# A hybrid decoder layer: first channel block prepared inside the attention stage, and the channel stage's steps reordered

### What does this kernel compute?

```python
def layer(x, c):                                   # x: 8 x 4096 x 1024 float32
    sh1, sc1, g1, sh2, sc2, g2 = split(silu(c) @ w_ada + b_ada, 6)
    h = rms_norm(x, norm1_g) * (1 + sc1) + sh1
    q, kv, gate_logits, gate_b, gate_c, xin = split(h @ w_in)
    attn = nsa_mixer(...)                          # compressed, selected and window branches
    conv = gate_b * causal_dwconv3(gate_c * xin)
    mixed = concat(group_rms_norm(attn), group_rms_norm(conv))
    x = x + g1 * (mixed @ w_out)                   # this is x1
    h2 = rms_norm(x, norm2_g) * (1 + sc2) + sh2
    g_pre = causal_dwconv3(h2 @ w_ffn_gate)        # D_FF = 2816
    return x + g2 * ((silu(g_pre) * (h2 @ w_ffn_up)) @ w_ffn_down)
```

### Which lines change?

In attention: the first channel block's x1 (256 tokens) is loaded in the last S stage, squared on ACT after the last exp, normalised on POOL, transposed on PE between X5 and X6 of the tail, and modulated on DVE. Four weight chunks are loaded there as well. To make room, the K and Q loads of the window branch go two blocks ahead, and the casts of the weights are issued in the S stages alone. In the channel stage: x1 of block 1 is loaded behind chunk 7; the modulation of the following blocks moves from DVE to ACT; the four down matmuls of a chunk go to four steps instead of one; and the reads of the four down banks go to four steps instead of two.

```diff
-    for i, (kind, tb, k) in enumerate([("M", NTB - 1, 1)] + [("X", NTB - 1, i) for i in range(8)]):
+    tail = [("M", NTB - 1, 1)] + [("X", NTB - 1, i) for i in range(6)] + [("T", 0, 0), ("T", 0, 1)] + [("X", NTB - 1, i) for i in (6, 7)]
+    for i, (kind, tb, k) in enumerate(tail):
...
 # attention, ScalarE, behind the last exp
+                        E.wait_ge(s_x1f, 16)
+                        for s in range(NS):
+                            E.activation(out=xnf[:, s, :], in_=x1f0[:, s, :], func=AF.Square, accum_out=ssf[:, s:s + 1]).then_inc(s_sqf, 1)
...
 # attention, VectorE
+                                elif kind == "T":
+                                    b = src[:].bitcast(BF16).rearrange("p (f t) -> p f t", f=4)
+                                    for q in range(4):
+                                        fc = 4 * j + q
+                                        d = E.tensor_scalar(out=hTf0[:, fc, 2:TBF + 2], in0=b[:, q, :], scalar1=ab[:, 8 + fc:9 + fc], scalar2=mod[:, 8 + fc:9 + fc],
+                                                            op0=ALU.mult, op1=ALU.add)
+                                    d.then_inc(s_rel, 1)
...
 # attention, GpSimd
-                                    if kind == "W" and tb >= 1 and h % 2 == 0 or kind == "S" and tb in (1, 2, 3) and h % 2 == 0:
+                                    if kind == "S" and tb >= 1 and h % 2 == 0:
...
+                                if (tb, g) == (NTB - 1, 1):
+                                    E.wait_ge(s_sqf, NS)
+                                    E.tensor_scalar(out=rstf[:], in0=ssf[:], scalar1=1.0 / D, scalar2=EPS, op0=ALU.mult, op1=ALU.add).then_inc(*kp.up())
...
+                                    for s in range(NS):
+                                        E.tensor_scalar(out=xnf[:, s, :], in0=x1f0[:, s, :], scalar1=rstf[:, s:s + 1], scalar2=None, op0=ALU.mult).then_inc(s_xnf, 1)
...
 # attention, SyncE
+                            if tb + 2 < NTB:
+                                E.wait_ge(s_pv, unit_banks_end[at["W", tb, 7]])
+                                load_kw(tb + 2)
+                                load_qA(tb + 2)
+                            if tb == NTB:
+                                E.wait_ge(s_pv, unit_banks_end[at["W", NTB - 1, 7]])
+                                E.dma_start(out=x1f0, in_=out_d[0:TBF, :].rearrange("(s p) d -> p s d", p=128)).then_inc(s_x1f, 16)
+                                E.wait_ge(s_fc, 16 * NFF)
+                                for c in range(4):
+                                    E.dma_start(out=wcr[:, c, :], in_=wf_s[c]).then_inc(s_wfp, 16)
...
 # channel stage, down matmuls
-            def down_steps(c):
-
-                if c < 3:
-                    return [c - 3]
-                return {3: [], 4: [], 5: [0, 1], 6: [2, 3]}.get(c, [c - 3])
+            down_at = {}
+            for fb in range(NFB):
+                for c in range(NFF):
+                    for i in range(4):
+                        down_at.setdefault(fb * NFF + max(c, 1) + 3 + i, []).append((fb, c, i))
...
 # channel stage, ScalarE (was VectorE's, behind its product of steps 11 and 14)
+                    def mod_h(fb, i):
+                        E.wait_ge(s_tp, 2 * (fb - 1) + i + 1)
+                        b = ring[place["T", fb, i] % 4][:].bitcast(BF16).rearrange("p (f t) -> p f t", f=4)
+                        for f in range(4):
+                            fc = 4 * i + f
+                            d = E.activation(out=hTs[fb % 2][:, fc, 2:TBF + 2], in_=b[:, f, :], func=AF.Identity, scale=ab[:, 8 + fc:9 + fc],
+                                             bias=mod[:, 8 + fc:9 + fc])
+                        d.then_inc(s_hT, 1)
+
                     for k in range(NFB * NFF + 1):
                         fb, c = k // NFF, k % NFF
+                        if c == 11 and fb + 1 < NFB:
+                            mod_h(fb + 1, 0)
+                        if c == 14 and fb + 1 < NFB:
+                            mod_h(fb + 1, 1)
...
 # channel stage, VectorE
-                        if c in (3, 4) and fb > 0:
-                            read_down(fb - 1, 2 * c - 6)
-                            read_down(fb - 1, 2 * c - 5)
+                        if c in (3, 4, 5, 6) and fb > 0:
+                            read_down(fb - 1, c - 3)
...
 # channel stage, SyncE
-                    load(0)
-                    for c in range(NFF):
-                        E.wait_ge(s_fc, 16 * NFF)
-                        E.dma_start(out=wf[:, c, :], in_=wf_s[c]).then_inc(s_wf[c // 2], 16)
-                    load(1)
+                    for c in range(4, NFF):
+                        E.dma_start(out=wfr[:, c - 4, :], in_=wf_s[c]).then_inc(s_wf[(c - 4) // 2], 16)
+                        if c == 7:
+                            load(1)
```

More of the change, by code:

```diff
@@ L215, in build_program @@
         s_fc = sem("ffn_cast")
+        early = sb0("early", [128, 4, D])
+        wcr = sb0("wcr", [128, 4, 3072], BF16)
+        hTf0 = sb0("hTf0", [128, 8, TBF + 2], BF16)
+        ssf = sb0("ssf", [128, NS]); rstf = sb0("rstf", [128, NS])
+        x1f0 = early[:, 0:2, :]
+        xnf = early[:, 2, :].bitcast(BF16).rearrange("p (s d) -> p s d", s=NS)
         with ExitStack() as stW:
@@ L228, in build_program @@
             s_masks = sem("m_masks")
+            s_wfp = sem("m_first_wf_in")
             s_spill = [sem(f"p_spill{i}") for i in range(4)]
@@ L236, in build_program @@
                 wkv = sb("wkv", [128, 8, N_KV], BF16); wq = sb("wq", [128, 8, N_Q], BF16); wv = sb("wv", [128, 8, N_V], BF16)
-                wc = [sb(f"wc{i}", [128, 8, N_C], BF16) for i in range(4)]
+                wc = [wcr[:, i, :].rearrange("p (k n) -> p k n", k=8) for i in range(4)]
                 hT = [sb(f"hT{i}", [128, 8, TB], BF16) for i in range(2)]
@@ L255, in build_program @@
                 rs = [sb("rs0", [128, TB]), sb("rs1", [128, TB])]
-                nst = [sb(f"nst{i}", [128, TB], BF16) for i in range(4)]
+                nst = [hTf0[:].rearrange("p k t -> p (k t)")[:, i * TB:(i + 1) * TB] for i in range(4)]
                 cbias = sb("cbias", [128, 4])
@@ L696, in _ @@
                             if w is wc:
-                                E.dma_start(out=wc[i][:], in_=winc_d[i]).then_inc(s_wc[i], 16)
+                                E.dma_start(out=wc[i], in_=winc_d[i].rearrange("p (k n) -> p k n", k=8)).then_inc(s_wc[i], 16)
                             else:
@@ L833, in build_program @@
                 s_dve, s_pool = sem("m_dve_step"), sem("m_pool_step")
+                s_x1f, s_sqf, s_xnf = sem("m_first_x1_in"), sem("m_first_square"), sem("m_first_xn")
                 with nc.Block() as block:
@@ L909, in fill @@
                                     m = E.transpose(out=o[:].bitcast(BF16)[:, s * 128:(s + 1) * 128], in_=selb[i][:, s, :], identity=ident_bf[:])
+                            elif kind == "T":
+                                E.wait_ge(s_xnf, NS)
+                                b = o[:].bitcast(BF16).rearrange("p (f t) -> p f t", f=4)
+                                for q in range(4):
+                                    for s in range(NS):
+                                        m = E.transpose(out=b[:, q, s * 128:(s + 1) * 128], in_=xnf[:, s, (4 * i + q) * 128:(4 * i + q + 1) * 128], identity=ident_bf[:])
                             elif kind == "M":
@@ L946, in _ @@
                             weighted(p)
-                        for f in range(len(fills) - 9, len(fills)):
+                        for f in range(len(fills) - 11, len(fills)):
                             fill(f, 0, 8)
@@ L1039, in _ @@
                         d.then_inc(s_init, 1)
+                        E.memset(ap=hTf0[:, :, 0:2], constant=0.0)
                         E.dma_start(out=wout[:, 4:8, :], in_=wout_d[4:8].rearrange("k p n -> p k n")).then_inc(s_woc, 16)
@@ L1086, in _ @@
                                 E.tensor_tensor(out=rso[:], in0=rso[:], in1=mhalf[:], op=ALU.pow).then_inc(s_rso, 1)
+                                if (tb, g) == (NTB - 1, 1):
+                                    E.wait_ge(s_sqf, NS)
+                                    E.tensor_scalar(out=rstf[:], in0=ssf[:], scalar1=1.0 / D, scalar2=EPS, op0=ALU.mult, op1=ALU.add).then_inc(*kp.up())
+                                    E.wait_ge(s_pool, kp.n)
+                                    E.tensor_tensor(out=rstf[:], in0=rstf[:], in1=mhalf[:, 0:NS], op=ALU.pow).then_inc(*kp.up())
+                                    E.wait_ge(s_pool, kp.n)
+                                    for s in range(NS):
+                                        E.tensor_scalar(out=xnf[:, s, :], in0=x1f0[:, s, :], scalar1=rstf[:, s:s + 1], scalar2=None, op0=ALU.mult).then_inc(s_xnf, 1)
                         for c in casts:
@@ L1103, in load_ks @@
                                 E.dma_start(out=ksT[0:64, g, tb * TB:(tb + 1) * TB], in_=k_s[0][g * 64:(g + 1) * 64, tb * TB:(tb + 1) * TB]).then_inc(s_ks[tb % 2], 16)
```

(89 more changed lines are left out.)

1 line of the change is left out of this document (removed).

### What did one profiled run look like?

The page is one execution under the profiler, slowest core; times in us unless marked ns, Lnnn a source line. Parts: engine busy times, 40 slices in busy tenths (PEclk is TensorE's granted clock), DMA queues, the critical chain, the costliest instruction groups (busy, mean ns, idle before and its releaser), DMA issues. The chain is left out here.

```text
span 2533.2 us, 54775 instructions; the slowest of 8 cores (2477.9 to 2533.2 us)
## 1 busy us (share of the span) xinstructions
PE 2151.1 (85%) x18318; PEld 1404.3 (55%) x18611; DVE 1200.8 (47%) x2833; ACT 1257.3 (50%) x1942; POOL 717.3 (28%) x617
## 2 busy tenths in 40 slices
PE   6799999767686888888888638999999999999998
PEld 1344444444454555555555425666666666666665
DVE  0466756376453535242331114555555555555554
ACT  1455555345576888888888512333333333333322
POOL 4275570164342423231222211111111111111111
PEclk8899999879898999999999868999999999999999
DMA  9844643438837302020010180000000000000000
GB/s 247 147 130 110 188 113 88 86 65 141 143 94 129 102 20 83 18 83 10 27 52 27 62 311 35 35 34 35 34 35 34 35 35 35 34 34 35 35 18 34
DMA packets 65116, 190.71 MB, mean 75 GB/s; under 512 B 10856, under 2 KB 36912, under 8 KB 61952
## 3 DMA queue, kind: packets, MB, share of 16 engines
q1 hardware_dynamic: 56688, 157.34, 19.6%
q0 software_dynamic: 8160, 29.86, 8.7%
HBM read 172.99 MB, written 61.64 MB: 93 GB/s over the span
## 5 line engine op out<-in xcount | busy, mean ns | idle before, releaser
L957 ACT ACTIVATE m_PT<-m_slot 128x1024 bf16<-128x1024 f32 (+2 forms) x768 | 723.0, 975 | 219.3 <-PE m_sum L897 62.0
L1255 ACT ACTIVATE f_A<-f_ring,pv 128x256 f32<-128x256 f32 x352 | 166.4, 473 | 713.4 <-PE f_ring L1219 713.4
L1223 PE MATMUL f_ring<-f_hT,f_wf 128*128 128x256 bf16 x2816 | 368.8, 273 | 49.1 <-DVE f_act L1296 42.5
L1287 DVE SCALAR_TENSOR_TENSOR f_t<-f_ring,pv,f_A 128x256 f32<-128x256 f32 x352 | 169.9, 483 | 467.4 <-ACT f_A L1255 467.4
L1219 PE MATMUL f_ring<-f_hT,f_wf 128*128 128x258 bf16 x2816 | 373.0, 274 | 21.8 <-DVE f_act L1296 17.1
L866 PE MATMUL m_slot<-m_qS,m_ksT 128*128 128x512 bf16 (+3 forms) x1060 | 312.9, 363 | 67.5 <-ACT m_PT L957 45.0
L897 PEld LDWEIGHTS m_sum<-w_V,m_PT 128*128 128x128 bf16 x5424 | 259.8, 99 | 159.8 <-issue 46.9
L1219 PEld LDWEIGHTS f_ring<-f_hT,f_wf 128*128 128x128 bf16 x2816 | 271.5, 98 | 132.2 <-issue 40.8
L1204 PE MATMUL f_down<-f_wf,f_act 128*128 128x512 bf16 x1281 | 334.9, 380 | 6.7
L1223 PEld LDWEIGHTS f_ring<-f_hT,f_wf 128*128 128x128 bf16 x2816 | 269.9, 97 | 103.1 <-issue 65.9
L897 PE MATMUL m_sum<-w_V,m_PT 128*128 128x65 bf16 x5424 | 291.8, 196 | 40.0 <-DVE m_tmp L1003 20.2
(11 more groups left out here) (181 smaller groups left out, 2760.8 us busy)
## 6 DMA issues: line engine op xcount, KB each, us to landing
p_wr<-w_ada SPq DMA_DIRECT2D x8, 2304.0 KB, 12.1
w_ffn_scratch<-w_ffn POOLq DMA_DIRECT2D x22, 768.0 KB, 14.1
f_wf<-w_ffn_scratch SPq DMA_DIRECT2D x22, 768.0 KB, 23.8
w_early<-x SPq DMA_DIRECT2D x32, 512.0 KB, 8.3
m_xr<-x SPq DMA_DIRECT2D x32, 512.0 KB, 8.8
out<-m_xr SPq DMA_DIRECT2D x32, 512.0 KB, 2.7
f_x1t<-out SPq DMA_DIRECT2D x16, 1024.0 KB, 4.9
out<-f_x1t SPq DMA_DIRECT2D x16, 1024.0 KB, 4.0
```

The source lines that it names most:

```text
L957: E.activation(out=PT[p % 3][:, 0:n], in_=slot[p % len(SLOTB)][:, 0:n], func=AF.Exp).then_inc(s_exp, 1)
L1223: m = E.matmul(out=b[:, 0:TBF], lhsT=wu(c, kc), rhs=hT[:, kc, 2:TBF + 2], start=(kc == 0), stop=(kc == 7))
L1255: E.activation(out=A0[k % 3][:], in_=ring[place["G", fb, c] % 4][:, 0:TBF], func=AF.Identity, scale=fw(0, c)).then_inc(s_A, 1)
L1287: E.scalar_tensor_tensor(out=tt[k % 3][:], in0=G[:, 1:TBF + 1], scalar=fw(1, c), in1=A0[k % 3][:], op0=ALU.mult, op1=ALU.add).then_inc(s_t ...
```

### What were the times without the change?

| | |
|---|---|
| median of three runs | 2537.16 us |
| profiled execution, its own time | 2534.93 us |
| span of the profiled execution (slowest core, 4) | 2533.2 us |
| spans of the eight cores | 2477.9 to 2533.2 us |
| granted PE clock of the eight cores, mean | 0.954 to 0.966 |
| PE, DVE, ACT, POOL busy over the span | 2151.1, 1200.8, 1257.3, 717.3 us |
| core 4, 1460 to 1600 us: PE busy, granted clock, traffic | 85.23 of 140 us, 0.80, 161 GB/s |
| core 4, 1600 to 2520 us: PE busy, granted clock, traffic | 874.43 of 920 us, 1.00, 32 GB/s |
| L1255, ACT activate on 128x256 from PSUM, mean | 473 ns |
| L1019, DVE product on 128x512 from PSUM, mean | 690 ns |
| L1326, POOL add on 128x512, mean | 1271 ns |

### What was expected?

PE was taken to set the end of both stages, with gains only where it stands still between them. The terms -19.5 - 25 + 3 - 1 = -42.5 gave 2494 us, likely between 2480 and 2512.

### Did it help?

Run time went down by 3.1%.

| | before | after |
|---|---|---|
| profiled execution, its own time | 2534.93 us | 2449.84 us |
| span of its slowest core | 2533.2 us (core 4) | 2448.3 us (core 6) |
| spans of the eight cores | 2477.9 to 2533.2 us | 2432.4 to 2448.3 us |
| start of the last attention transposes, latest core | 1440.9 us | 1410.7 us |
| from there to the first channel gate matmul, slowest core | 46.0 us | 24.2 us |

The ratio of after to before is 0.9691 (95% interval 0.9654 to 0.9728), 3.1% faster or about 78 us. The two profiled slowest cores differ by 84.9 us: 30.2 up to the last attention transposes, 21.8 from there to the first channel gate matmul, 32.8 in the channel stage. Both cores reach attention at 485 us, so the 30.2 us lie in attention.

A forecast was written before the change was run, and what follows sets the result against it.

The forecast's parts named there:

- within 2%: Whole kernel: time within 2% of before, chance 0.71; faster by over 2% had 0.25, slower by over 2% 0.04.
- the steady blocks: Channel stage's steady blocks: spread downs and reads win, modulation on ACT costs about +24 us; net +3 us.
- the end of the kernel: Tail of the kernel: gains 1 us.
- the first hole: PE idle before the first gate matmul: block 0 made ready in attention starts PE 20.4 us sooner; -19.5 us net.
- the second hole: PE's 25.5 us wait in block 0, caused by block 1's x1 load behind 22 weight chunks; loading sooner brings -25 us.
- The attention stage itself stays, within 3 us.: Attention stage: its own length was claimed unchanged, within 3 us.
- the +24 us for the modulation on ACT: Steady blocks: four ACT operations before the tap of steps 11 and 14 hold act back 0.8 us more at 30 places.
- -21 for the spread downs and reads: Steady blocks: spreading downs and reads takes 15 us of PE waits on L1223, and 6 us for f_hT fall too.
- The time feared if each place cost 3 us, about 2555: Slower case: tap, silu and DVE taps queue behind ACT's modulation at 30 places; blocks lose about 70 us.
- Restart of PE's clock: Behind the second hole: slow matmuls (1.86 us where 1.04 is usual) and the downs after them give back 2.7 us.

### Why was the prediction wrong?

The prediction was 2494 us (2480 to 2512) and "within 2%" as the likeliest; the kernel became 3.1% faster (ratio 0.9691, 0.9654 to 0.9728), with a profiled time of 2449.84 us. The direction was right and the size was not: 42 us were forecast and about 78 came.

**Main cause of the outcome.** The largest part, 30.2 of the 84.9 us between the profiled slowest cores, comes from attention, where the moved weight casts no longer hold up the loads of the slow cores; the forecast had none of it. Preparing the first channel block in attention brings 21.8, and issuing the x1 load of the second block sooner about 20; both were foreseen. The steady blocks bring about 12 and the end of the kernel 1. Against the forecast's terms attention is 30 us better, the steady blocks 15 and the first hole 2, and the second hole 5 worse: together the 42 us by which the profiled spans differ from the forecast.

**The first step that failed: "The attention stage itself stays, within 3 us."** It became 30.2 us shorter on the slowest core. The changed kernel issues the weight casts in the S stages alone, four a block, where before they came in the W and S stages of blocks 1 to 3, up to eight a block. Before, in the window of 600 to 700 us of core 4, the DMA engines were busy 0.80 of the time, a 512 KB load of the output projection's input took up to 38.9 us where its median was 6.2, and PE was busy 68.2 us where the fastest core's was 81.7. With only the casts' rule changed in the kernel before, the share fell to 0.46, no core waited for that load, and the kernel took 2491.22 and 2493.03 us (ratio 0.9852, 0.9794 to 0.9910). With only that rule put back in the changed kernel, the time rose from 2449.84 to 2473.66 us in the profiled runs. The page before had the sign: eight cores with the same work spanned 2477.9 to 2533.2 us. The forecast took the slowest core's total and asked only what its stage borders cost. Between the fastest cores (2477.9 us before, 2432.4 after) the gain is 45.5 us, close to the forecast's 42.5, but by chance: attention became 7.5 us longer there and the rest 53 us shorter. Not separated: whether the W stages are the wrong place or eight casts a block are too many. Also open is why some cores lose more: before, cores 0 and 2 alone were early; with only the second block's x1 load moved, cores 0, 2, 4 and 6 were the late ones.

**A part of the change worked against it.** Loading K and Q two blocks ahead puts six loads ahead of a small table at the stage's start, which then takes 17.4 us to land and not 6.4. DVE reads no sum before it has this table, and PE waits 12.3 us once. Alone in the kernel before, this load order moved the time by a ratio of 0.9981; with it undone in the changed kernel, attention ended 14 us earlier on the mean core (1391.9 against 1405.8 us at the last transposes), with a profiled time of 2435.74 us. On the mean core these transposes started at 1419.8 us before, at 1391.0 with only the casts moved, at 1423.9 with only the load order changed and at 1405.8 with both. The prediction did not price this at all.

**First hole: right.** Forecast -19.5 us for preparing block 0 in attention; from the last attention transposes to the first gate matmul it is 46.0 before and 24.2 after on the slowest core, -21.8, and 44.5 and 24.8 on the mean core, -19.7. This rests on the traces; no run took it alone.

**Second hole: cause right, size too large.** Forecast -25 us for issuing the x1 load sooner, 2.7 of them for matmuls that no longer run slow behind the hole. Alone in the kernel before, it brought 25 us of channel stage (1044.1 to 1019.1 us on the mean core). In the changed kernel PE comes 20 us sooner to the same queue, the load lands 14.5 us after its issue, and 5.3 us of hole stay on the slowest core where 3 were forecast. From the first gate matmul to the first transposes in block 0 it is 57.4 us before and 36.3 after, of which 6 deferred down matmuls are 1.3 us: about -20.

**The second step that failed: the +24 us for the modulation on ACT.** It made the steady blocks +3 us in the forecast; measured are -12 (from the first transposes of block 0 to PE's last matmul 978.2 before, 967.5 after, and the deferred 1.3 us). The other term, -21 for the spread downs and reads, was nearly right: with the modulation back on DVE and the rest of the change kept, a block takes 61.79 us where it took 63.07 before, which is 19 us in fifteen blocks. The modulation on ACT adds 0.50 us a block to that, 7.4 us of channel stage in all and not 24. The waits for it did grow, from 16.1 to 33.9 us, or 0.6 us at each of 30 places where 0.8 was forecast without a row for it; but the waits do not hold the pace. Steps 3 to 6 of a block took 11.95 us before (1584.78 to 1596.73) and 10.37 after (1512.26 to 1522.63), 1.4 us less after the down matmul that moved out; the steps around the two transposes took 0.5 us more (16.72 to 17.23). The time feared if each place cost 3 us, about 2555, should by the forecast's own terms read about 2560; nothing like it came.

**Restart of PE's clock: right for a hole that is gone, not given back in the changed kernel.** The gate matmuls of step 0 take 1.88 us for eight before and after, at a granted clock of 0.50, and 1.06 later, at 1.00: PE has stood idle ahead of them in both. The Trainium skill, "TensorE: Matmul & The Clock Gate", section "What's actually happening", gives 1.2 GHz for a PE that idled and 2.4 GHz for a busy one. The trace agrees: eight gate matmuls start 1.67 us ahead of the next group at first and 0.89 us ahead later. With the x1 load moved alone no hole is left, and the up matmuls there take 1.04 us. In the changed kernel they take 1.86 us behind the 5.3 us hole of the slowest core, at a clock of 0.50 again, so there the 2.7 us are not won. On cores 1 and 5, behind holes of 2.2 and 1.9 us, they take 1.04.

### What carries over to other kernels?

When cores with equal work differ by 2% in their spans, compare the slowest with the fastest, window by window, before pricing anything else; the difference is a gain that a change can bring or take. Moving a background transfer in time is a change to price by itself, even if its bytes stay the same. A prefetch put first in a queue delays whatever small load the next engine waits for, and a freed engine is relief only if the operations' new home is off the chain.

### What did the runs show of the hardware?

- The same bytes cost unlike DMA time by when they are moved. The 22 casts of 768 KB took 14.1 us to land on the median of the slowest core before and 9.0 with only their rule changed, and their queue's 29.86 MB took 8.7% of the DMA engines' span before and 8.0% then. The DMA share of the window of 600 to 700 us fell from 0.80 to 0.46, at 140 and 109 GB/s, with 8 and 5 casts issued in it; the longest landing of the 512 KB load beside them fell from 38.9 to 9.1 us. The Trainium skill, "DMA: Bandwidth & Descriptors", section "Queues, rings and completion order", says that each DMA engine takes turns between the queues that have work for it. The traces agree in so far as SP's loads land later while POOL's casts are under way; they do not show the turns.
- The cores hit are not fixed. With the casts in the W stages, the last attention transposes started 48 us apart between cores in the kernel before (1392.7 to 1440.9 us), with cores 0 and 2 early, and 35 us apart with only the second block's x1 load moved (1403.6 to 1438.5), with cores 3, 5 and 7 early. With the casts moved they were 11 us apart (1384.7 to 1395.4 us).
- Not every idle stretch of PE cost it its clock. In the same execution of the changed kernel the up matmuls behind holes of 1.9 and 2.2 us ran at the usual 1.04 us for eight, and those behind holes of 4.4 to 5.4 us at 1.83 to 1.87.
